# Delta-rule mixer: turns of the gate rows inside the last value projection, second gram alternating with turned keys and values

**Profiler page.** How to read it: one execution, slowest core, us unless ns; L and a number is a source line. 1 busy time by engine, 2 the same in 40 slices (tenths; PEclk the granted TensorE clock), 3 DMA queues, 4 the chain that set the end, 5 groups by cost and what they waited for, 6 DMA issues and landing times.

```text
span 1309.9 us, 24050 instructions
## 1 busy us (share of the span) xinstructions
PE 1275.0 (97%) x10247; PEld 1103.8 (84%) x10247; DVE 894.4 (68%) x1467; ACT 679.8 (52%) x1228; POOL 84.4 (6%) x103
## 2 busy tenths in 40 slices
PE   9999999999999999999999999999999999999997
PEld 6978888889967888888897997888887987788886
DVE  6886666673585665756998747676658466866676
ACT  6875544462494554544662534554544478445452
POOL 3000500000060000000001600000000000000000
PEclk9999999999999999999999999999999999999999
DMA  9445555544312555553343003655554441555550
GB/s 352 158 179 209 186 191 186 191 173 168 145 66 71 208 193 193 193 193 129 139 184 131 4 5 104 250 193 194 193 193 167 187 145 64 210 193 193 193 193 33
DMA packets 17498, 214.48 MB, mean 164 GB/s; under 512 B 1960, under 2 KB 2128, under 8 KB 4720
## 3 DMA queue, kind: packets, MB, share of 16 engines
q1 hardware_dynamic: 15888, 205.43, 42.8%
q0 software_dynamic: 1504, 7.52, 1.6%
HBM read 211.87 MB, written 1.06 MB: 163 GB/s over the span
## 4 chain that ended last, share of the span: by engine, by line
PE 81%; DVE 10%; ACT 6%; issue 1%; DMA 1%; SPq 0%; DVEq 0%; ACTq 0%
PE psum L695 25%; PE psum L669 13%; PE psum L675 7%; PE psum L485 4%; PE psum L486 4%; PE psum L487 4%; DVE w_low L1968 3%; ACT w_high L1414 2%; PE psum L1216 2%; PE psum L1057 1%; PE psum L1174 1%; PE psum L584 1%; PE psum L1344 1%; PE psum L580 1%; PE psum L1130 1%
## 5 line engine op out<-in xcount | busy, mean ns | idle before, releaser
L1968 DVE TENSOR_TENSOR w_low<-ring,w_high 128x1024 fp32r<-128x1024 f32 x372 | 443.3, 1227 | 193.3 <-ACT w_high L1414 193.3
L1414 ACT ACTIVATE w_high<-ring 128x1024 fp32r<-128x1024 f32 x372 | 372.7, 1048 | 127.0 <-PE psum L695 105.5
L695 PE MATMUL psum<-w_high,up_split 128*128 128x512 f32 x1024 | 287.6, 391 | 0.9 <-DVE up_split L2123 0.9
L695 PEld LDWEIGHTS psum<-w_high,up_split 128*128 128x128 f32 x1024 | 190.3, 188 | 40.6 <-issue 2.7
L669 PE MATMUL psum<-act_split,w_high 128*128 128x512 f32 x768 | 191.6, 391 | 0.0
L695 PE MATMUL psum<-w_low,up_split 128*128 128x512 f32 x512 | 163.2, 390 | 0.0
L669 PEld LDWEIGHTS psum<-act_split,w_high 128*128 128x128 f32 x768 | 139.6, 189 | 26.0
L485 PE MATMUL psum<-act_split,w_high 128*128 128x256 f32 x448 | 129.6, 289 | 0.0
L1515 ACT ACTIVATE up_split<-work 128x256 fp32r<-128x256 f32 x112 | 46.8, 418 | 159.4 <-DVE work L2116 148.8
L486 PE MATMUL psum<-act_split,w_high 128*128 128x256 f32 x448 | 126.7, 283 | 0.0
L487 PE MATMUL psum<-act_split,w_low 128*128 128x256 f32 x448 | 126.6, 283 | 0.0
(11 more groups left out here) (355 smaller groups left out, 1884.3 us busy)
## 6 DMA issues: line engine op xcount, KB each, us to landing
ring<-weights SPq DMA_DIRECT2D x95, 2048.0 KB, 7.7
work<-rows POOLq DMA_DIRECT2D x4, 1024.0 KB, 5.1
ring<-weights SPq DMA_DIRECT2D x4, 512.0 KB, 8.4
work<-rows POOLq DMA_DIRECT2D x4, 512.0 KB, 5.8
x<-x_in SPq DMA_DIRECT2D x2, 512.0 KB, 4.6
work<-t_bias POOLq DMA_DIRECT2D x1, 1024.0 KB, 7.6
out<-x SPq DMA_DIRECT2D x4, 256.0 KB, 2.1
con<-consts SPq DMA_DIRECT2D x1, 576.0 KB, 21.5
```

The source lines that it names most:

```text
L695: last = mm(bank(acc[(th, n)]), up_split[:, m, a, P * th:P * th + P], w[:, f], start=start and i == 0, stop=stop and i == len(pairs) - 1, ...
L1414: A(high[:, HIGH_SLOT[name], f], ring[:, n % RING, f], ACT.Copy).then_inc(weights_high, 1)
L1968: V.tensor_tensor(low[:, n % RING, f], ring[:, n % RING, f], high[:, HIGH_SLOT[name], f].bitcast(f32), ALU.subtract).then_inc(weights_spli ...
```

**Old kernel.**

- median of 3 runs: 1311.26 us (1311.18 to 1314.3)
- profiled execution: 1311.84 us
- its span in the trace: 1309.9 us
- granted TensorE clock (share of full): 0.995
- TensorE matmul busy: 1275.0 us (97%)
- VectorE busy: 894.4 us (68%)
- ScalarE busy: 679.8 us (52%)
- GpSimd busy: 84.4 us (6%)

**Computes.**

```python
def step(S, inp):
    r_t, w_t, k_t, v_t, a_t, b_t = inp
    sa = jnp.einsum('bhij,bhj->bhi', S, a_t)
    S = (S * w_t[:, :, None, :] + sa[..., None] * b_t[:, :, None, :]
         + v_t[..., None] * k_t[:, :, None, :])
    y_t = jnp.einsum('bhij,bhj->bhi', S, r_t)
    return S, y_t
...
y = _layer_norm(y, lnx_g, lnx_b, GN_EPS)
y = y + jnp.sum(r * k * r_k, axis=-1, keepdims=True) * v
y = y * g
return y @ w_o
```

**Modification.** The gram of the gate rows is computed inside the last value projection after steps 17, 19, 22 and 25 instead of 20, 23, 26 and 29, and the two calls that turn the gate rows follow it inside the projection, after steps 27 and 29, instead of behind it. The gram of the keys, which came as four calls in eight banks, now alternates over two banks with turned keys and then turned values in the two others. ScalarE copies the turned gate rows before the values, then keys, then values; it adds the bias to the values after the first level's copies instead of before the key copies. VectorE masks the second gram before the bonus products instead of after, and gates the values in the second level of the inverse instead of the first. The first level's banks start at another number.

```diff
--- before.py
+++ after.py
@@ -157,15 +157,20 @@
                (("w_r", 0), 2), ("kk_b", 4), (("w_r", 1), 2), ("w_v", 3)]:
     _turns(_n, _w)
 _v0 = BANK[TURN["w_v"]]
-for _n, _at in [("gram_b", (4, 5, 6, 7, 4, 5, 6, 7)), ("w_v_last", (3,)), ("bt", (4, 5, 6, 7)), ("bonus", (0, 1, 2, 3)),
-                ("vt", (4, 5, 6, 7)), ("gram_k", (4, 5, 6, 7, 0, 1, 2, 3)), ("kt", (4, 5, 6, 7))]:
-    TURN[_n] = len(BANK)
+TURN["gram_k"], TURN["kt"], TURN["vt"] = [], [], []
+for _n, _at in [("gram_b", (4, 5, 6, 7, 4, 5, 6, 7)), ("bt", (4, 5, 6, 7)), ("w_v_last", (3,)), ("bonus", (0, 1, 2, 3)),
+                ("gram_k", (4, 5)), ("kt", (6, 7)), ("gram_k", (4, 5)), ("kt", (6, 7)),
+                ("gram_k", (4, 5)), ("vt", (6, 7)), ("gram_k", (4, 5)), ("vt", (6, 7))]:
+    if _n in ("gram_k", "kt", "vt"):
+        TURN[_n] += range(len(BANK), len(BANK) + 2)
+    else:
+        TURN[_n] = len(BANK)
     for _i in _at:
         USE.append(BANK.count((_v0 + _i) % 8))
         BANK.append((_v0 + _i) % 8)
 W_V = [TURN["w_v"] + _i for _i in range(3)] + [TURN["w_v_last"]]
 for _l in range(1, LEVELS):
-    _turns(("inv_t", _l), 4)
+    _turns(("inv_t", _l), 4, (_v0 + 4) % 8 if _l == 1 else None)
     _turns(("inv_xy", _l), 4)
 
 for _t in range(NT):
@@ -1141,25 +1146,26 @@
 
             def gram_beside(step):
 
-                if step >= 20 and step % 3 == 2:
-                    if step == 20:
-                        pe.wait_ge(sig("decayed"), 3)
-                    pair = (step - 20) // 3
+                if step == 17:
+                    pe.wait_ge(sig("decayed"), 3)
+                if step in (17, 19, 22, 25):
+                    pair = (17, 19, 22, 25).index(step)
                     across(TURN["gram_b"] + 2 * pair, 2 * pair, gram(RW_B), 2 * CH)
+                if step in (27, 29):
+                    across(TURN["bt"] + step - 27, 2 * (step - 27), swap(chunks(RW_B)), CH)
 
             project("rw_v1", TURN["w_v"] + 2, v_split, beside=gram_beside, second=TURN["w_v_last"])
-            for i in (0, 2):
-                across(TURN["bt"] + i, 2 * i, swap(chunks(RW_B)), CH)
             head_sums(TURN["bonus"], buf(RW_TMP), "rk_prod", [1, 1, 1, 1])
-            for q in W_V:
-                read_out(pe, q)
-            for i in (0, 2):
-                across(TURN["vt"] + i, 2 * i, swap(chunks(RW_V), "center"), CH)
             pe.wait_ge(sig("decayed"), 4)
-            for i in range(0, NC, 2):
-                across(TURN["gram_k"] + i, i, gram(RW_K), 2 * CH)
-            for i in (0, 2):
-                across(TURN["kt"] + i, 2 * i, swap(chunks(RW_K)), CH)
+            for i in range(4):
+                across(TURN["gram_k"][2 * i], 2 * i, gram(RW_K), 2 * CH)
+                if i < 2:
+                    across(TURN["kt"][2 * i], 4 * i, swap(chunks(RW_K)), CH)
+                else:
+                    if i == 2:
+                        for q in W_V:
+                            read_out(pe, q)
+                    across(TURN["vt"][2 * i - 4], 4 * (i - 2), swap(chunks(RW_V), "center"), CH)
 
             def merged(q, l, c0):
 
@@ -1185,11 +1191,11 @@
                     merged(TURN[("inv_xy", l)] + i, l, 2 * i)
 
             for i in range(4):
-                read_out(pe, TURN["vt"] + i)
+                read_out(pe, TURN["vt"][i])
                 read_out(pe, TURN["bt"] + i)
-                read_out(pe, TURN["kt"] + i)
+                read_out(pe, TURN["kt"][i])
             for c in range(NC):
-                read_out(pe, TURN["gram_k"] + c)
+                read_out(pe, TURN["gram_k"][c])
             def turn_heads(tc):
 
                 q = TURN[("wkv_turned", tc)]
@@ -1777,28 +1783,34 @@
             receptance(2)
             receptance(3)
             split("rw_v1")
+            def turned_in(q, i, dst):
+
+                first = 16 * (i // 2) + i % 2
+                filled(q)
+                taken(A(work[:, dst, :].rearrange("p (u t) -> p u t", t=CH)[:, first:first + 15:2, :],
+                        bank2(q, 8), ACT.Copy), q)
+
+            for i in range(4):
+                turned_in(TURN["bt"] + i, i, RW_BT)
             filled(TURN["w_v_last"])
             for i, q in enumerate(W_V):
                 taken(A(chunks(RW_V)[:, 2 * i:2 * i + 2, :], bank2(q), ACT.Copy), q)
             act.wait_ge(sig("decayed"), 4)
-            for name, dst in (("bt", RW_BT), ("vt", RW_VT), ("kt", RW_KT)):
-                if name == "kt":
+            for i in range(4):
+                turned_in(TURN["kt"][i], i, RW_KT)
+            for i in range(4):
+                turned_in(TURN["vt"][i], i, RW_VT)
+            for l in range(1, LEVELS):
+                for i in range(4):
+                    q = TURN[("inv_t", l)] + i
+                    filled(q)
+                    taken(A(buf(RW_T1)[:, i * 512:i * 512 + 512], bank(q), ACT.Copy), q)
+                if l == 1:
                     for c in range(NC):
                         if c % 2 == 0:
                             read_out(act, TURN["bonus"] + c // 2)
                         v = chunks(RW_V)[:, c, :]
                         done(A(v, v, ACT.Identity, bias=col("lnx_b", c)), "v_shifted")
-                for i in range(4):
-                    q = TURN[name] + i
-                    first = 16 * (i // 2) + i % 2
-                    filled(q)
-                    taken(A(work[:, dst, :].rearrange("p (u t) -> p u t", t=CH)[:, first:first + 15:2, :],
-                            bank2(q, 8), ACT.Copy), q)
-            for l in range(1, LEVELS):
-                for i in range(4):
-                    q = TURN[("inv_t", l)] + i
-                    filled(q)
-                    taken(A(buf(RW_T1)[:, i * 512:i * 512 + 512], bank(q), ACT.Copy), q)
                 if l < 5:
                     split("rw_o0", [l - 1])
                 if l > 1:
@@ -2526,18 +2538,18 @@
 
             for i in range(4):
                 turn_blocks(i)
-            filled(TURN["vt"] + 3)
+            for c in range(NC):
+                q = TURN["gram_k"][c]
+                filled(q)
+                taken(V.tensor_tensor(rw_gk.rearrange("p c n t -> p (c n) t")[:, 8 * (c // 2) + c % 2:8 * (c // 2) + 8:2, :],
+                                      bank2(q, NT), gram_mask, ALU.mult), q)
+            filled(TURN["vt"][3])
             for i in range(4):
                 s = slice(512 * i, 512 * i + 512)
                 q = TURN["bonus"] + i
                 filled(q)
                 taken(V.scalar_tensor_tensor(buf(RW_V)[:, s], bank(q), float(DH), buf(RW_V)[:, s],
                                              ALU.mult, ALU.mult), q)
-            for c in range(NC):
-                q = TURN["gram_k"] + c
-                filled(q)
-                taken(V.tensor_tensor(rw_gk.rearrange("p c n t -> p (c n) t")[:, 8 * (c // 2) + c % 2:8 * (c // 2) + 8:2, :],
-                                      bank2(q, NT), gram_mask, ALU.mult), q)
 
             for l in range(1, LEVELS):
                 for i in range(4):
@@ -2549,7 +2561,7 @@
                     if l < LEVELS - 1:
                         settle()
                         turn_blocks(i)
-                if l == 1:
+                if l == 2:
                     dve.wait_ge(sig("v_shifted"), NC)
                     for i in range(4):
                         read_out(dve, TURN["g_z"] + i)
```

**Outcome.** About level: a run takes 0.32% more time than it did.

The changed kernel took 1317.12 us (median of 6 runs, 1314.03 to 1318.73), beside 1311.22 us for the kernel before in the same comparison: a ratio of 1.0032, with a 95% interval of 1.0020 to 1.0043. It is slower, by about 4 us by that ratio (the two medians lie 5.9 us apart). The profiled execution took 1318.3 us, with a span of 1316.4 us and a mean granted TensorE clock of 0.992, after 0.995.

What follows compares the result with a forecast made beforehand. TensorE was taken to bound the kernel between the last value projection and the inverse. An inverse starting 1.7 us earlier, less 1.15 us lost inside it, gave 0.6 us faster: 1310.7 us, from 1307.8 to 1313.4.

Steps and rivals of the forecast that it cites:

- What bounds the kernel there: Between the last value projection and the triangular inverse, TensorE bounds the kernel; its chain of waits is almost only matmuls.
- three pauses: TensorE's only losses between last value projection and inverse: 1.88, 0.64 and 1.80 us, 4.32 us together, 0.33% of the span.
- The stop in the third level: In the inverse, TensorE's third level would stand some 1.7 us before its merge, as ScalarE waits for the later gating.
- the stretched product: TensorE's product in the inverse's third level, 4.30 us before the change, should shrink to about 3.75 us.
- The net loss up to that point: In the inverse, the third level's stand of some 1.7 us against the shrinking product: net loss 1.15 us.
- The waits of the new order: Before the inverse, TensorE stands about 1 us for the bonus sums' banks and 1.6 us for VectorE's masks: 2.6 us.
- the old pauses: TensorE's 4.32 us of pauses before the inverse; if they vanish under 2.6 us of new waits, it starts 1.7 us earlier.
- The strongest way to end slower: Before the inverse, the three pauses are TensorE's instruction supply, stay, and new waits come on top: about 1315.0 us.

**Why the prediction was wrong.**

Forecast was 1310.7 us, from 1307.8 to 1313.4, 0.6 us faster, and with a chance of 0.87 within 0.3% of the time before; measured was 1317.12 us beside 1311.22 us, a ratio of 1.0032 (1.0020 to 1.0043).

**Main cause: a stop of TensorE that lowers its clock.** The change lets VectorE gate the values in the second level of the triangular inverse instead of the first, but ScalarE still waits for the gated values in the second level, ahead of the third level's copies. So ScalarE sits 6.44 us and TensorE stands 2.00 us for it. Behind that stop TensorE's granted clock was 0.56, then 0.50, then 0.71 in windows that span 12 us, about 10 us at half clock, and the stretch from there to the recurrence took 23.83 us instead of 19.64. Filling the stop with nine matmuls of zeros, with every wait kept, held the clock there at 1.00 in the profile; the mean clock of its ten executions was 0.994 to 0.997 (0.990 to 0.996 without the fill), and the ratio came down to 1.0012 (1.0002 to 1.0021). Putting the gating back into the first level brought it to 1.0012 too (1.0001 to 1.0022). The late gating alone, in the kernel before, gave 1.0020 (1.0010 to 1.0030), with a stop of 1.62 us at the same place and a clock of 0.60 behind it; with that stop filled it gave 1.0009 (1.0000 to 1.0018) and a clock of 1.00.

**What bounds the kernel there: right.** TensorE's chain was named as the bound, with three pauses, 4.32 us, as the most that a reordering could win. In the changed kernel VectorE's masks stand in that chain too (1.18 and 1.30 us), and the reordering won nothing of the 4.32 us.

**The stop in the third level: foreseen, but priced as idle time alone.** The prediction said that TensorE would stand some 1.7 us there, as ScalarE still waits in the second level; it stood 2.00 us. It also said that the stretched product before it would shrink from 4.30 us to about 3.75; it took 3.98. The net loss up to that point, forecast as 1.15 us, was 1.75 us in the traces. The step that failed is the price of a stop: that TensorE's work behind it goes on at full speed was taken for granted. In the profiled execution the two rounds of products behind the stop took 4.64 us longer at the low clock, and the stretch to the recurrence 4.19 us longer, about twice the stop.

**The waits of the new order: right in size.** Forecast were 2.6 us (1 us for the bonus sums, which wait for ScalarE's copies of the values, and 1.6 us for VectorE's masks); measured were 0.84 + 1.27 + 0.53 = 2.64 us.

**That the old pauses vanish under them: wrong.** The forecast of an inverse that starts 1.7 us earlier needed that. Of the pauses of 1.88, 0.64 and 1.80 us the first went, but 0.28 and 1.41 us of the others stayed, so that TensorE's idle time from 664 us to the inverse was 4.46 us instead of 4.32: nothing was won. The prediction also put at nothing what the regrouping costs TensorE itself: for the same number of matmuls in that stretch it was busy 55.61 us instead of 54.79. So the inverse started 0.88 us later. With the reordering alone (gating back in the first level) the kernel was 0.12% slower than before (0.01 to 0.22%), about 1.6 us. The strongest way to end slower that the prediction named was that these pauses are TensorE's instruction supply and stay, with the new waits on top, at 1315.0 us. The traces fit its first half: each of the 17 pauses without a releaser (0.28 to 1.88 us) that TensorE has ahead of the inverse in the seven profiles ends 1.2 to 1.5 us after a 16 KB block of the instruction queue has landed. They stayed in part, and this is the smaller share of the loss.

**The size.** The reordering alone gives 0.12% and the late gating alone 0.20%, which sum to the 0.32% of the change, each known to about 0.1%. Filling the stop took 0.20 to 0.22% away from the changed kernel (1.0032 and 1.0034 to 1.0012), some 2.7 us: less than the 4.19 us of the one profile, and the clock does not fall in every execution. Ten executions of the changed kernel on one chip ran from 1313.65 us at a mean clock of 0.996 to 1320.98 us at 0.990, and in the profile of the second fastest one, 1314.23 us, the clock stayed at 1.00 behind a stop of 1.89 us at the same place. What the idle time of the stop costs by itself the timed runs do not settle: with the stop filled and with the stop removed the ratio is 1.0012 both times, with intervals 0.2% wide.

**What to carry to other kernels.**

Where one engine's work is moved to a later step, look for the engines that wait for it by position in their own program, and move those waits along; here ScalarE's wait was not moved, so what that gives is not shown. A wait that stops a TensorE-bound chain is to be priced with the clock in mind: look at the granted clock in the windows behind stops of that length in the profile, and count the products behind the stop at the lower level as a possible case. A reordering that trades one wait for another is worth only the difference, less what smaller groups of products cost TensorE itself, and a pause with no releaser in the profile should not be counted as won.

**What the runs showed of the hardware.**

- A stop of TensorE of 2.00 us was followed by a granted clock of 0.50, the lower of its two levels of 1.2 and 2.4 GHz, for about 10 us (0.56, 0.50 and 0.71 in windows that span 12 us), while TensorE was busy again. A stop of 1.62 us, with the late gating alone, was followed by 0.60 over 7 us and 0.88 over the next 5 us. In another execution of the changed kernel a stop at the same place had no such effect (1.89 us, 1.00 behind it), and pauses of 1.88 and 1.80 us in the kernel before had none. So the length of the stop alone does not decide it; what does, no run here shows. The Trainium skill, page "TensorE: Matmul & The Clock Gate", section "The HAM clock gate (the "warmup" mystery)", says that the clock is gated by how busy the array has been of late, and that this watch is not tied to the start of a kernel. The two profiles of the changed kernel agree with that: one stop at the same place, clock 0.56 behind it in one and 1.00 in the other, 4.1 us apart in span.
- Nine matmuls of zeros, 1.9 to 2.1 us of work that nobody reads, lowered the ratio to the kernel before from 1.0032 to 1.0012, with mean clocks of 0.994 to 0.997 over ten executions instead of 0.990 to 0.996.
- A pause of TensorE ahead of the inverse (1.80 us before, 1.41 us after, 0.86 us with the gating put back, 0.51 us in a second profile of the changed kernel) comes at the same place in all of them, 6 records before the end of the turns, where the program has no wait. The Trainium skill, page "Runtime: NRT & Kernel Launch", section "Instruction fetch mechanics", says that an engine's instructions are fetched in blocks of 256. In the changed kernel 127 products, each with its weight load, lie between the pause of 0.28 us and that of 1.41 us, which fits one block. In the traces a 16 KB block of the instruction queue lands 1.44 us before the end of the first of these two pauses and 1.43 us before the end of the second, and over all seven profiles 1.2 to 1.5 us before the end of each of the 17 such pauses ahead of the inverse. That TensorE waited for these blocks is a reading of the times; no run here changed the blocks alone.
- A projection matmul behind a group of small products took 0.32 us in the chain of waits, where the others took 0.12 us.
